# Part of the last projection between the last gates, with its weights in bf16, eight tiles in flight and the last sums on DVE

**Profiler page.** How to read it: one execution, slowest core, us unless ns; L and a number is a source line. 1 busy time by engine, 2 the same in 40 slices (tenths; PEclk the granted TensorE clock), 3 DMA queues, 4 the chain that set the end, 5 groups by cost and what they waited for, 6 DMA issues and landing times.

```text
span 2224.7 us, 34474 instructions; the slowest of 8 cores (2212.3 to 2224.7 us)
## 1 busy us (share of the span) xinstructions
PE 1738.0 (78%) x10496; PEld 917.4 (41%) x10496; DVE 1494.7 (67%) x1812; ACT 1302.0 (59%) x1656; POOL 435.5 (20%) x850
## 2 busy tenths in 40 slices
PE   3768888898888887788876789867778787865677
PEld 1345545555555545555454334422323232321233
DVE  2745567656765577665776437627898999997754
ACT  2734555545555555555555223338999999997321
POOL 1012211221122212222112300002232323132300
PEclk9789988989889998998987579978888888987889
DMA  9212221221312112111112256411313132313256
GB/s 196 81 29 39 36 53 34 46 50 30 59 25 45 27 25 40 25 26 28 25 31 39 40 122 201 173 24 11 46 29 48 20 48 38 40 29 76 76 167 183
DMA packets 119393, 131.19 MB, mean 59 GB/s; under 512 B 97808, under 2 KB 97936, under 8 KB 115114
## 3 DMA queue, kind: packets, MB, share of 16 engines
q0 software_dynamic: 40192, 54.53, 15.7%
q1 hardware_dynamic: 75952, 66.08, 10.5%
q10 hardware_dynamic: 3072, 8.39, 1.2%
HBM read 151.63 MB, written 31.88 MB: 82 GB/s over the span
## 4 chain that ended last, share of the span: by engine, by line
PE 48%; issue 18%; DVE 14%; ACT 14%; POOLq 2%; DMA 1%; POOL 1%; ACTq 0%; DVEq 0%; SPq 0%
PE ps L664 21%; PE ps L576 6%; PE ps L843 3%; PE ps L679 3%; DVE arena L1496 3%; PE ps L593 2%; PE ps L867 2%; PE ps L853 2%; DVE arena L1385 2%; ACT arena L1147 1%; DVE arena L1383 1%; POOLq L382 1%; ACT arena L1039 1%; DVE arena L1458 1%; PE ps L643 1%
## 5 line engine op out<-in xcount | busy, mean ns | idle before, releaser
L664 PE MATMUL ps<-arena 128*128 128x512 bf16 (+1 forms) x2560 | 541.6, 366 | 6.9 <-ACT arena L1007 6.3
L664 PEld LDWEIGHTS ps<-arena 128*128 128x128 bf16 x2560 | 247.3, 100 | 248.4 <-issue 41.4
L444 POOL TENSOR_SCALAR arena<-arena,small 128x128 bf16<-128x128 f32 x544 | 196.2, 382 | 476.8 <-DVE arena L1349 247.6
L1353 DVE SCALAR_TENSOR_TENSOR arena<-arena,small,ps 128x128 f32<-128x128 f32 x512 | 144.9, 342 | 212.3 <-PE ps L712 193.5
L867 PE MATMUL ps<-arena 128*128 128x512 bf16 (+1 forms) x640 | 180.1, 405 | 72.7 <-ACT arena L1147 59.7
L843 PE MATMUL ps<-arena 128*128 128x512 bf16 (+1 forms) x640 | 155.6, 411 | 60.4 <-DVE arena L1463 59.0
L679 PE MATMUL ps<-arena 128*128 128x256 bf16 x1152 | 178.9, 323 | 19.9 <-DVE arena L1361 19.9
L1016 ACT ACTIVATE arena<-ps 128x512 f32<-128x512 f32 (+1 forms) x160 | 88.7, 554 | 174.3 <-PE ps L664 173.8
L1147 ACT ACTIVATE arena<-ps,rgvh 128x512 f32<-128x512 f32 (+1 forms) x320 | 181.2, 654 | 14.0 <-PE ps L867 10.3
L476 POOL TENSOR_TENSOR arena<-arena 128x2048 f32<-128x2048 f32 x16 | 74.6, 4663 | 424.5 <-DVE arena L1481 424.5
L679 PEld LDWEIGHTS ps<-arena 128*128 128x128 bf16 x1152 | 126.5, 115 | 55.2 <-issue 22.2
(11 more groups left out here) (165 smaller groups left out, 3266.9 us busy)
## 6 DMA issues: line engine op xcount, KB each, us to landing
arena<-hgw POOLq DMA_DIRECT2D x16, 1024.0 KB, 8.6
arena<-adaw POOLq DMA_DIRECT2D x12, 1024.0 KB, 10.0
arena<-x SPq DMA_DIRECT2D x4, 2048.0 KB, 36.1
arena<-rgw POOLq DMA_DIRECT2D x32, 256.0 KB, 6.7
arena<-x SPq DMA_DIRECT2D x16, 512.0 KB, 5.2
x<-arena SPq DMA_DIRECT2D x16, 512.0 KB, 2.9
arena<-x SPq DMA_DIRECT2D x64, 128.0 KB, 2.7
out<-arena ACTq DMA_DIRECT2D x64, 128.0 KB, 2.6
```

What stands on the lines that cost most here:

```text
L444: e.tensor_scalar(out=Sbf[di][:, n, :], in0=Tst[di][(j - 1) % 4], scalar1=RV[d][:, n:n + 1], scalar2=1.0, op0=ALU.mult, op1=ALU.mult).then ...
L664: mm = e.matmul(pb[k % 2][:, 0:sz], lhsT=wq[:, kc, i * 128:(i + 1) * 128], rhs=hT0[:, kc, s0:s0 + sz], start=(kc == 0), stop=(kc == 7))
L1353: e.scalar_tensor_tensor(out=t, in0=Tst[di][(j - 1) % 4], scalar=RV[d][:, n:n + 1], in1=src, op0=ALU.mult, op1=ALU.add).then_inc(v_T, 1)
```

**Old kernel.**

| | before |
|---|---|
| time, median of 3 runs | 2228.81 us (2228.05 to 2397.49) |
| the profiled execution, its span on the slowest core | 2224.7 us |
| spans of the 8 cores in it | 2212.3 to 2224.7 us |
| busy share PE, DVE, ACT, POOL | 78%, 67%, 59%, 20% |
| the last stage's matmuls (L593), 512 of them | 117.7 us busy |
| chain that ended last, whole span | PE 48%, issue 18%, DVE 14%, ACT 14% |

**Computes.**

```python
xl, g_l = split(h_lat @ w_in)                 # 2048 channels each
xl = conv_centred(xl, conv_w, conv_b)
r  = sigmoid(xl . w_a[d] + b_a[d])            # per direction d, blocks of 256 channels
ig = sigmoid(xl . w_x[d] + b_x[d])
log_a = -RG_C * r * softplus(-lam[d])
a, u  = exp(log_a), sqrt(-expm1(2.0 * log_a)) * (ig * xl)
ylf, ylb = linear_scan(a, u) forward, and backward
y = ((ylf + ylb) * silu(g_l)).astype(w_out.dtype) @ w_out     # 2048 -> 1024
x = x + gate * y
return rms(x, final_norm_g)
```

**Change tried.** Four things are changed together. The output weights, which were read as f32 and cast on the way in, are cast once to bf16 in DRAM by 16 small DMAs that POOL issues during the heads of layer 0, one for each head; `wo1` is then loaded in bf16 by SP. The rings `ot1` and `x1s` have eight buffers, placed in parts of the memory that come free at different times. Tiles 4 to 7 get the first 14 of their 16 matmuls early (`pe_early`): three of the eight banks between the gates of the last channel tile, five behind them; ACT copies the eight partial sums from PSUM to SBUF (`act_stash`), and DVE adds them back later. The sum and product of the last two channel tiles go from POOL to DVE (`dve_sum`).

```diff
+    wo1b_d = dt("wo1b", [128, 16, D], BF16, kind="Internal").ap()
...
-        x1s = [A.f32(1024) for _ in range(4)]
-        ot1 = [A.bf16(13 * 128).rearrange("p (c t) -> p c t", t=128) for _ in range(4)]
+        x1s = (tiles_at(rx_off + NT, 2) + tiles_at(rx_off + 2 * NT, 2) + tiles_at(ring_off + 2 * NT, 2)
+               + tiles_at(rt_off, 2))
+        ot1 = ots_at(h1_off + 8192, 1) + ots_at(axb_off, 1) + ots_at(xcb_off + NT, 2) + ots_at(xcb_off, 2) + ots_at(wx_off, 2)
+        A.at(0)
+        stash = [A.f32(512) for _ in range(8)]
...
         def sp_out1(e):
-            x1v = x1_d.rearrange("(r w) d -> w r d", w=64)
-            e.wait_ge(r_w, 2 * NCT)
-            e.wait_ge(r_xb, NCT)
+            e.wait_ge(r_un, gate_unit(NCT - 3) + 20)
+            load_ot1(e, 4)
+            load_ot1(e, 5)
+            e.wait_ge(r_un, g_unit(NCT - 1) + 4)
+            e.wait_ge(wb_cast, 16 * 16)
+            for half in range(2):
+                e.dma_start(out=wo1[:, half * 8:(half + 1) * 8, :], in_=wo1b_d[:, half * 8:(half + 1) * 8, :]).then_inc(ld_wo1, 16)
+            for i in (6, 7, 0, 1):
+                load_ot1(e, i)
+            e.wait_ge(r_w, 2 * NCT - 2)
+            for i in range(4):
+                load_x1(e, i)
             e.wait_ge(r_un, slot_unit(NCT))
-            for i in range(16):
-                if i >= 4:
-                    e.wait_ge(o_mm, 2 * (i - 4) + 2)
-                e.dma_start(out=ot1[i % 4], in_=o1_d[i][:, 0:13]).then_inc(ld_ot[i % 4], 16)
-                if i >= 4:
-                    e.wait_ge(st_x1[i % 4], 64 * (i // 4))
-                for w in range(4):
-                    e.dma_start(out=x1s[i % 4][32 * w:32 * w + 32, :], in_=x1v[4 * i + w]).then_inc(ld_x1[i % 4], 16)
+            load_ot1(e, 2)
+            load_ot1(e, 3)
+            e.wait_ge(r_h, 2 * NCT - 2)
+            load_x1(e, 4)
+            load_x1(e, 5)
+            e.wait_ge(r_u, 2 * NCT - 1)
+            load_x1(e, 6)
+            load_x1(e, 7)
+            for i in range(8, 16):
+                e.wait_ge(o_mm, 2 * (i - 8) + 2)
+                load_ot1(e, i)
+                e.wait_ge(st_x1[i % 8], st_mid[i % 8] + 64)
+                load_x1(e, i)
...
-        def load_wo1(e):
-            e.wait_ge(r_un, g_unit(NCT - 1) + 4)
-            for half in range(2):
-                e.dma_start(out=wo1[:, half * 8:(half + 1) * 8, :], in_=rgwo_d[:, half * 8:(half + 1) * 8, :]).then_inc(ld_wo1, 16)
+        def cast_wo1(e, c):
+            e.dma_start(out=wo1b_d[:, c, :], in_=rgwo_d[:, c, :]).then_inc(wb_cast, 16)
...
                 if hp + 1 < NH:
                     load_wq(e, hp + 1)
+                if ha >= 0:
+                    cast_wo1(e, ha)
...
-                if c == NCT - 1:
-                    load_wo1(e)
-                if c >= 1:
+                if 1 <= c < NCT - 1:
                     pool_sum(e, c - 1)
                     pool_gate(e, c - 1)
...
+        def pe_early(e, n):
+            i, half = 4 + n // 2, n % 2
+            if n == 0:
+                e.wait_ge(r_cl, NCT)
+                e.wait_ge(r_cc, NCT)
+                e.wait_ge(r_gt, NCT - 2)
+                e.wait_ge(ld_wo1, 32)
+            if n == 5:
+                e.wait_ge(r_ev, slot_unit(NCT))
+            if half == 0:
+                e.wait_ge(ld_ot[i], ld_mid[i] + 16)
+            pe_out1_part(e, i, half, range(14)).then_inc(o_early, 1)
+
         def pe_out1(e):
-            e.wait_ge(r_ev, slot_unit(NCT))
-            e.wait_ge(r_cl, NCT)
-            e.wait_ge(r_cc, NCT)
-            e.wait_ge(ld_wo1, 32)
-            for i in range(4):
-                e.wait_ge(ld_ot[i], 16)
-                for half in range(2):
-                    pe_out1_part(e, i, half, range(13))
+            for n in range(3, 8):
+                pe_early(e, n)
             e.wait_ge(r_gt, NCT - 1)
             for i in range(4):
+                e.wait_ge(ld_ot[i], ld_mid[i] + 16)
                 for half in range(2):
-                    pe_out1_part(e, i, half, range(13, 15))
-            e.wait_ge(r_gt, NCT)
+                    e.wait_ge(o_st, 2 * i + half + 1)
+                    pe_out1_part(e, i, half, range(15))
+            e.wait_ge(r_last, 1)
             for i in range(4):
                 for half in range(2):
                     pe_out1_part(e, i, half, range(15, 16)).then_inc(o_mm, 1)
             for i in range(4, 16):
-                e.wait_ge(ld_ot[i % 4], 16 * (i // 4 + 1))
+                if i >= 8:
+                    e.wait_ge(ld_ot[i % 8], ld_mid[i % 8] + 32)
                 for half in range(2):
                     e.wait_ge(o_gt, 2 * i + half - 7)
-                    pe_out1_part(e, i, half, range(16)).then_inc(o_mm, 1)
+                    pe_out1_part(e, i, half, range(14, 16) if i < 8 else range(16)).then_inc(o_mm, 1)
...
                     u = gate_unit(c) + 10 * d + 5 * axi + p
+                    if c == NCT - 1 and axi == 0 and p == 3:
+                        for n in ((0, 1), (2,))[d]:
+                            pe_early(e, n)
                     pe_unit_free(e, u)
...
+        def act_stash(e):
+            e.wait_ge(r_gt, NCT - 1)
+            for n in range(8):
+                e.wait_ge(o_early, n + 1)
+                e.copy(out=stash[n], in_=pb[n]).then_inc(o_st, 1)
...
         def dve_out1(e):
             for i in range(16):
...
-                    e.tensor_tensor(out=tmp1[half], in0=pb[k % 8], in1=gate1[:, hs], op=ALU.mult).then_inc(o_gt, 1)
-                    e.wait_ge(o_gt, k + 1)
+                    if 4 <= i < 8:
+                        e.wait_ge(o_st, k - 7)
+                        e.tensor_tensor(out=tmp1[half], in0=pb[k % 8], in1=stash[k - 8], op=ALU.add).then_inc(o_gt, 1)
+                        e.wait_ge(o_gt, k + 1)
+                        e.tensor_tensor(out=tmp1[half], in0=tmp1[half], in1=gate1[:, hs], op=ALU.mult).then_inc(o_keep, 1)
+                        e.wait_ge(o_keep, k - 7)
+                    else:
+                        e.tensor_tensor(out=tmp1[half], in0=pb[k % 8], in1=gate1[:, hs], op=ALU.mult).then_inc(o_gt, 1)
+                        e.wait_ge(o_gt, k + 1)
                     e.tensor_tensor(out=xo[:, hs], in0=tmp1[half], in1=xo[:, hs], op=ALU.add).then_inc(o_add, 1)
...
+        def dve_sum(e, c, done):
+            hb_, hf_ = RG[(2 * c + 1) % 4], RG[(2 * c) % 4]
+            e.wait_ge(r_h, 2 * c + 2)
+            e.wait_ge(r_gt, NCT - 2)
+            e.tensor_tensor(out=hb_[:, 256:NT], in0=hb_[:, 256:NT], in1=hf_[:, 256:NT], op=ALU.add).then_inc(r_sm, 1)
+            e.wait_ge(r_sm, c - NCT + 3)
+            e.wait_ge(r_ev, g_unit(c) + 4)
+            e.tensor_tensor(out=RO[c % 3], in0=RO[c % 3], in1=hb_[:, 256:NT], op=ALU.mult).then_inc(done, 1)
...
                     scan_b(e, c - 1)
+                if c >= NCT - 1:
+                    dve_sum(e, c - 1, r_gt if c == NCT - 1 else r_last)
```

More of the change, by code:

```diff
@@ L191, in build_nc @@
         RA = [A.f32(NT) for _ in range(3)]
+        wx_off = A.off
         wx = [A.bf16(8 * 128).rearrange("p (k n) -> p k n", n=128) for _ in range(2)]
         wg = [A.bf16(8 * 128).rearrange("p (k n) -> p k n", n=128) for _ in range(2)]
+        axb_off = A.off
         axb = [A.bf16(8 * 256).rearrange("p (q n) -> p q n", n=256) for _ in range(2)]
         assert A.off <= 22272
+        rt_off = A.off
         RT = [A.f32(NT) for _ in range(2)]
@@ L207, in build_nc, with tiles_at, ots_at @@
         A.at(rx_off)
-        x1s = [A.f32(1024) for _ in range(4)]
         tmp1 = [A.f32(512) for _ in range(2)]
         junk2 = A.bf16(1024)
-        A.at(xcb_off)
-        ot1 = [A.bf16(13 * 128).rearrange("p (c t) -> p c t", t=128) for _ in range(4)]
+        def tiles_at(off, n):
+            A.at(off)
+            return [A.f32(1024) for _ in range(n)]
+        def ots_at(off, n):
+            A.at(off)
+            return [A.bf16(13 * 128).rearrange("p (c t) -> p c t", t=128) for _ in range(n)]
+        x1s = (tiles_at(rx_off + NT, 2) + tiles_at(rx_off + 2 * NT, 2) + tiles_at(ring_off + 2 * NT, 2)
[3 more added lines that the diff above has]
+        stash = [A.f32(512) for _ in range(8)]
         XL = ps_all[:, 0:2304]
@@ L243, in build_nc @@
         ld_ot, ld_x1, st_x1 = [[sem("%s%d" % (n, i)) for i in range(4)] for n in ("ld_ot", "ld_xo", "st_xo")]
+        ld_ot, ld_x1, st_x1 = ld_ot + ld_oa, ld_x1 + ld_ox, st_x1 + st_ox
+        ld_mid, st_mid = (0, 0, 0, 0, 80, 80, 64, 64), (0, 0, 0, 0, 64, 64, 64, 64)
+        wb_cast, o_early, o_keep, o_st, r_sm, r_last = [sem(n) for n in ("wb_cast", "o_early", "o_keep", "o_st", "r_sm", "r_last")]
         r_un, r_xl, r_ev, r_th, r_a, r_s = [sem("r_" + n) for n in ("un", "xl", "ev", "th", "a", "s")]
@@ L333, in sp_rg, with load_ot1, load_x1 @@
             e.wait_ge(st_o[2], 16 * 4)
-        def sp_out1(e):
-            x1v = x1_d.rearrange("(r w) d -> w r d", w=64)
-            e.wait_ge(r_w, 2 * NCT)
-            e.wait_ge(r_xb, NCT)
-            e.wait_ge(r_un, slot_unit(NCT))
```

(64 more changed lines are left out.)

**Outcome.** The kernel now needs 1.7% less time.

| | before | after |
|---|---|---|
| median time | 2228.4 us | 2191.0 us (2190.2 to 2191.8) |
| ratio, 95% interval | | 0.9831 [0.9808, 0.9854] |
| span of the profiled execution, slowest core | 2224.7 us | 2189.4 us |
| spans of the 8 cores in it | 2212.3 to 2224.7 us | 2175.5 to 2189.4 us |
| busy share PE, DVE, ACT, POOL | 78%, 67%, 59%, 20% | 79%, 69%, 60%, 19% |

The change takes 37 us off, 1.7% [1.46, 1.92].

A forecast was written before the change was run, and what follows sets the result against it. PE was taken to set the start of the last stage: ready at 2109, + 16 + 56 + 3 + 11 = 2195 against 2224.7, 29.7 us less; minus 2.7 for casts and held gates, 27 net. Predicted 2202 us, range 2190 to 2216.

The forecast's parts named there:

- 112 matmuls, 25 us, are moved ahead of the last result: Last stage: 112 matmuls, 25 us, move ahead of the last result, partly into PE's idle stretches of 14.80 and 12.64 us.
- tile 8 then waits 16 us for a bank that DVE has to read: Last stage: tile 8 needs tile 4's bank, read by DVE in 17 operations and three final products, about 16 us.
- 256 matmuls take 56 us and 3 more for a low clock, the tail stays 11 us, and DVE's own work stays just under that: After the bank wait: 256 matmuls 56 us, low clock about 3, tail 11; DVE's own work, 72 us, just under that.
- PE, not the sums, sets the start of the outputs: Start of the outputs: DVE's sum and product cost some 5 us, done by 2102, before PE is ready.
- PE is ready at about 2109, 2 us later than before: After the last gates: from 2064.7, 70 + 120 matmuls take 42 us and low clock some 2, so ready about 2109.
- The casts and held-up gates cost 2.7 us: Heads and last gates: weight casts queued on POOL and gates held up by early matmuls take 2.7 us off the gain.
- the rival: Casts delay POOL's states 3 us in each of 16 heads, 48 us; early matmuls hold gates 10 more; about 2258 us.
- the forecast's sum, 86 us: From PE's start on the outputs to the end: 16 bank wait, 56 matmuls, 3 low clock, 11 tail.

**Why the prediction came out too small.**

Forecast were 2202 us, 27 us less than before, with a range of 2190 to 2216; measured were 2191.0 us, 37 us less, ratio 0.9831 [0.9808, 0.9854], at the very edge of the range. Within 2% was the likeliest case, and it came. The path of the last stage was forecast as the trace shows it; when PE could start on the outputs was not.

**The main cause of the gain is that the last stage no longer stalls on DMA.** In the kernel before, PE waited 13.9 us behind the last channel tile's result for activations, which stood in SP's queue behind a load that waited for a store, and it ran at a low clock after the wait; DVE waited 32.1 us for the residual `x1s`. The longest of PE's waits, in the timeline of the kernel before:

```profile
2119.16 1.80 ACTq L993 DMA_DIRECT2D out<-arena  x4
...
2122.76 1.70 SPq L347 DMA_DIRECT2D arena<-x  x4
...
2124.56 0.39 SPq L343 DMA_DIRECT2D arena<-o  x1
...
2130.55 37.41 PE L593 MATMUL ps<-arena 128*128 128x512 bf16 x160 [11.06 <-DMA arena<-o]
```

The store of tile 0 is issued, the load of `x1s` into its buffer waits for it, and the activations of tile 5 are issued behind that load. With waits as in rings of four put back into the changed kernel it took 2217.3 us in place of 2191.0, and PE waited 20.0 us for activations. With rings of eight as the only change to the kernel before, it took 2207.1 us against 2226.4, and PE did 392 matmuls in 87.2 us without a wait. In the stretch from the last scan to the end that is 20.6 of the 33.6 us gained.

The steps of the prediction, one by one:

- *112 matmuls, 25 us, are moved ahead of the last result; tile 8 then waits 16 us for a bank that DVE has to read.* Right, in both numbers: 112 matmuls at the 0.2167 us of the long run are 24 us, and 256 matmuls started 16.1 us after the first output product of DVE (2103.35 to 2119.48). The wait takes back most of what was moved. Taking the early matmuls out cost only 7 us: PE then had no bank to wait for, and did 392 matmuls in 87.1 us. The prediction's sum held this, but it did not say that the rings would bring the larger part.
- *256 matmuls take 56 us and 3 more for a low clock, the tail stays 11 us, and DVE's own work stays just under that.* Right: 58.4 us, and 11.5 us from their end to the end of the span. The granted clock was 0.50 from 2119 to 2125 us, that is 1.2 GHz, after 15 us in which PE had done 20 matmuls, and 1.00 (2.4 GHz) from 2125 to 2178. DVE was busy 62 of the 74 us from 2104 to 2178, and those 256 matmuls never waited for it.
- *PE, not the sums, sets the start of the outputs.* Right: with the last sums and products back on POOL the time was 2190.3 us. Without the early matmuls the sums do set the start, and DVE's sums (with the bf16 weights, for which nothing waits in this stretch) are worth 3.8 and 3.7 us in the stretch from the last scan to the end (107.3 to 103.5 with rings of eight, 127.9 to 124.2 with rings of four).
- *PE is ready at about 2109, 2 us later than before.* **This is the step that failed.** DVE's first output product began at 2103.35, against 2107.22 before: 3.9 us earlier, not 2 later, and 5.7 us earlier than forecast. The forecast let PE begin its 190 matmuls at 2064.7, the end of the last gates before, and added 2 us at low clock. In the changed kernel the gates ended at 2061.9: 1.6 us of that was this core's earlier arrival, and 1.2 us came from the gates themselves, since the early matmuls in them kept PE's clock up. For the same reason nothing was lost to a low clock: 200 matmuls took 43.3 us, 0.2167 each. That is 2.8 us at the start, 2 for the low clock, and the rest because the forecast rounded each matmul up to 0.22 us.
- *The casts and held-up gates cost 2.7 us.* Mis-sized: no cost shows. The kernels with casts reached the last channel tiles at 2043 to 2050 us, those without at 2043 to 2048, and the heads of layer 0 took 1062.5 to 1064.8 us with casts, 1063.1 to 1065.2 without, from DVE's first to its last state update; a cost of a us or two would not be seen in either. And the last gates were not held: the stretch from the forward scan of channel tile 14 to the end of the last scan was 41.1 us, where it had been 43.6. Of the 48 us that the rival gave to the casts nothing shows. But the gates could have been held: with the weights loaded in f32 at their old place, the first early matmul waited 25.7 us for them, this stretch took 57.3 us and the kernel 2210.0.

The 5.7 us at the start and the 2.7 us taken off for casts and gates make up the 8.3 us between the forecast 27 and the 35.3 us between the profiled spans; from the start on the forecast's sum, 86 us, was the measured one. The 2 us that the timed runs gained beyond the profiled spans lie within the spread of the slowest core.

This is how the clock was read. Windows of the slowest core before (window; us, busy time and count of PE, weight loads, DVE, ACT, POOL; granted clock, DMA share, GB/s):

```profile
2033.00:2047.00 14.00, 0.04 (x1) 0.00 (x0) 5.02 (x3) 13.92 (x8) 0.60 (x2) 0.63 0.89 169
2047.00:2060.00 13.00, 7.08 (x21) 2.39 (x22) 12.79 (x6) 9.05 (x14) 0.00 (x0) 0.63 0.66 142
2060.00:2066.00 6.00, 4.68 (x14) 1.64 (x14) 6.00 (x2) 5.34 (x10) 1.66 (x1) 0.67 0.00 0
```

And after, the same stages, then the long run, the wait for DVE, and the last 256 matmuls:

```profile
2032.00:2046.00 14.00, 6.20 (x28) 2.67 (x28) 5.00 (x3) 13.91 (x10) 0.00 (x0) 0.91 0.90 251
2046.00:2058.00 12.00, 9.43 (x34) 3.50 (x34) 11.87 (x5) 8.07 (x12) 0.00 (x0) 0.82 0.00 1
2058.00:2062.00 4.00, 3.42 (x15) 1.15 (x16) 3.92 (x1) 4.00 (x9) 0.00 (x0) 1.00 0.00 0
2062.00:2104.00 42.00, 42.00 (x197) 19.03 (x195) 35.41 (x15) 16.91 (x17) 0.00 (x0) 1.00 0.27 71
2104.00:2119.00 15.00, 7.42 (x20) 1.27 (x18) 13.73 (x20) 7.07 (x16) 0.00 (x0) 0.65 0.23 63
2119.00:2125.00 6.00, 5.52 (x14) 1.97 (x15) 5.50 (x8) 1.88 (x6) 0.00 (x0) 0.50 0.77 242
2125.00:2178.00 53.00, 52.84 (x244) 23.75 (x242) 43.03 (x57) 15.59 (x41) 0.00 (x0) 1.00 0.76 228
```

In the gates before, the clock was 0.63 to 0.67; with 42 early matmuls among them it was 0.82 to 1.00, and ACT's evictions of the last direction took from 2057.54 to 2063.01, 5.5 us, in place of 6.6. The other cores bear it out. In the changed kernel and in the two others with early matmuls and bf16 weights that stretch took 5.5 us at a clock of 1.00 on 14 of 24 cores, and 6.2 to 6.5 us at 0.73 or 0.74 on the other ten. In the kernels without early matmuls it took 6.2 to 6.8 us at 0.50 to 0.72 on all 28 cores read.

The Trainium skill, "TensorE: Matmul & The Clock Gate", section "Wait — 56ns, not 53.3ns?", gives 215.7 ns from start to start for matmuls of 512 columns at the full clock; the 0.2167 us of the long run agree.

**What to carry to other kernels.**

Work that is moved ahead of a dependency is worth only what the next limit leaves of it: ask what the engine will wait for in the time that was freed, here a PSUM bank that another engine must read first. When loads and reloads share one issuing queue, a load that waits for a store also holds every load behind it; here deeper rings, which change only when loads may start, were worth two to four times the reordered arithmetic. And filler work on a critical engine needs its data by the time the engine idles, or it holds the very work it was put between.

**What the runs showed of the hardware that was not expected.**

- POOL's sums slow DVE's products beside them: 9.35 us for two of 128x2304 with POOL at work, 5.02 without, while POOL's own sum took 6.71 us beside them and 4.50 alone. Together the two products and the sum alone would be 9.5 us, as if the engines took turns, one whole operation each: DVE's first product took 2.53 us, POOL's sum ended 6.71 us after its start, and DVE's second product took 6.90 us and ended 2.4 us after the sum. The Trainium skill, "SBUF — State Buffer", section "Who interferes with whom", says that a DVE instruction with two SBUF inputs contends with a GpSimd instruction that reads SBUF; the traces agree.
- The same 4.19 MB of weights took 26.6 us from issue to first matmul when they were cast from f32 on POOL's queue (2018.10 to 2044.65), and 16.6 us when loaded in bf16 by SP (2016.15 to 2032.74). The second half of these loads overlaps with other transfers in both, so the ratio is rough.
- 28 early matmuls in a stretch of 14 us lifted the granted clock in it from 0.63 to 0.91, and the gates behind them profited. Their last evictions took 5.5 us at a clock of 1.00 on six of the eight cores, 6.4 at 0.73 or 0.74 on two, where the kernel before had 6.6 to 6.8 us at 0.50 to 0.63.
